# Router product ahead of the norm, experts of several items spread among the others, and a first item of its own

### What does this kernel compute?

```python
mixed = (gate_a * y_a + gate_b * y_b) @ w_out
x = x + gt1 * rmsnorm(mixed, g_post_mix)
h = rmsnorm(x, g_pre_ffn) * (1.0 + sc2) + sh2        # 256 x 1024

logits = h @ w_router + b_router                     # 256 x 32
top_v, top_i = top_k(logits, 4)
comb = one_hot_sum(top_i, softmax(top_v))            # 256 x 32, four weights a row
for e in range(32):                                  # w1[e] 1024 x 2048, w2[e] 1024 x 1024
    a = clamped_swiglu(h @ w1[e] + b1[e])
    y = y + comb[:, e:e + 1] * (a @ w2[e] + b2[e])
x = x + gt2 * rmsnorm(y, g_post_ffn)
```

### What does the change do?

Four things are done together.

- The router works on rows that are not yet normed: `x * gain` is transposed and multiplied by the router's weights, and the logits are scaled by the row's inverse norm afterwards. What the shift row adds to the logits is multiplied out apart, during the projection of the attention output, and added to the router's bias. The normed `h2` is made after the transposes.
- The square root of each norm is taken by ScalarE; before, VectorE found the inverse root by integer arithmetic and Newton steps. The transposes of the first tile run ahead of the last output product.
- The experts are sorted by keys, with expert 0 first: those of more than one item are spaced evenly among those of one. Loads take their expert from `order_i`.
- Item 0 is written out ahead of the loop. The sorting products, the transposes of the combine weights, the tables and the biases of the second products are made between its products. It scatters nothing, and each later item scatters the one before it.

```diff
+            pe.wait_ge(b_gated, NT + 1)
+            for k in range(KD):
+                last = nc.tensor.matmul(bank(2)[:, k:k + 1], h2row[:, 0, k * P:(k + 1) * P], ident[:, 0:1],
+                                        start=True, stop=True)
+            last.then_inc(shift_turned, 1)
...
+                    if half == 1 and quarter == 0:
+                        pe.wait_ge(shift_copied, 1)
+                        product(bank(7)[0:E, KD:KD + 1], lambda k: wr[:, k, :], lambda k: shift_cols[:, k:k + 1], KD
+                                ).then_inc(shift_routed, 1)
...
             pe.wait_ge(tables_ready, 1)
-            for tt in range(NT):
-                route(tt)
+            turn_rows(0)
+            out_product(3, range(KD)).then_inc(out_done, 1)
+            route(0)
+            sum_tiles(0)
+            turn_rows(1)
+            route(1)
+            sum_tiles(1)
...
+            nc.tensor.matmul(bank(0)[0:E, 0:2], tri[0:E, 0:E], hot_cold[:, :], start=True, stop=True)
+            nc.tensor.matmul(bank(0)[0:E, 2:3], ones[0:E, 0:E], hot_cold[:, 1:2], start=True, stop=True)
+            nc.tensor.matmul(bank(0)[0:E, 3:4], ones[0:E, 0:E], hot_cold[:, 0:1], start=True, stop=True
+                             ).then_inc(rounds_summed, 1)
...
-            pe.wait_ge(combT_ready, 1)
-            pe.wait_ge(b2_loaded, 32)
-            pe.wait_ge(mixed_ready, 2 * NT)
-            for tt in range(NT):
-                second_biases(tt)
...
+            pe.wait_ge(pick_ready, 1)
+            pe.wait_ge(xe_ready, 1)
+            first_bias(0)
+            half_product(0, 0, 4, lambda kk: xe[:, kk, :], False, False,
+                         between=lambda i: (spread_keys, put_in_order)[i]())
+            half_product(1, 0, 4, lambda kk: xe[:, KH + kk, :], False, True,
+                         between=lambda i: (turn_weights, spread_tables)[i]())
+            pe.wait_ge(cp_ready, 1)
+            turn_selection(lambda tt, part: cp[:, tt, part, 0:1])
+            second_part_of_item(0, 0, True, biases_of_first_item)
+            last_item = pe.value_load(last_i[0:1, 0:1], min_val=E - 1, max_val=ITEMS - 2)
...
+            def take_root(count):
+                act.wait_ge(mean_ready, count + 1)
+                nc.scalar.activation(sq_root[:, :], root[:, 0, 0:1], ACT.Sqrt).then_inc(root_taken, 1)
...
+                    nc.vector.tensor_tensor(h2[:, tt, own], x[:, tt, own], h2row[:, 1, own], ALU.mult
+                                            ).then_inc(gained, 1)
...
+                    dve.wait_ge(h2_turned, 2 * tt + half + 1)
+                    dve.wait_ge(gained, 2 * tt + half + 1)
+                    nc.vector.scalar_tensor_tensor(h2[:, tt, own], h2[:, tt, own], st[:, 4 + tt:5 + tt],
+                                                   h2row[:, 0, own], ALU.mult, ALU.add).then_inc(h2_made, 1)
...
-                step(nc.vector.tensor_tensor(logit[:, tt, 0:E], bank(4 + 2 * tt)[:, P:P + E], br[:, :], ALU.add))
+                step(nc.vector.scalar_tensor_tensor(logit[:, tt, 0:E], bank(4 + 2 * tt)[:, P:P + E],
+                                                    st[:, 4 + tt:5 + tt], br[:, :], ALU.mult, ALU.add))
...
+            step(nc.vector.tensor_scalar(hot_cold[:, 0:1], rounds[:, :], 1.0, not_first, ALU.is_gt, ALU.mult))
+            nc.vector.tensor_tensor(hot_cold[:, 1:2], not_first, hot_cold[:, 0:1], ALU.subtract
+                                    ).then_inc(rounds_ready, 1)
...
+            step(nc.vector.tensor_scalar(keys[:, 0:2], bank(0)[0:E, 0:2], 2.0, 1.0, ALU.mult, ALU.add))
+            step(nc.vector.tensor_tensor(keys[:, 0:2], keys[:, 0:2], bank(0)[0:E, 2:4], ALU.mult))
+            step(nc.vector.tensor_tensor(keys[:, 0:2], keys[:, 0:2], hot_cold[:, :], ALU.mult))
+            step(nc.vector.tensor_scalar(keys[:, 2:3], keys[:, 0:1], keys[:, 1:2], float(E), ALU.add, ALU.mult))
+            step(nc.vector.tensor_tensor(keys[:, 2:3], keys[:, 2:3], own_id, ALU.add))
...
                 activate(0)
+                if first:
+                    item_tables()
...
-            with sp.Fori(1, E) as e:
-                freed = sp.value_load(free_i[0:1, bass.ds(e, 1)], min_val=1, max_val=UPI * ITEMS)
+            with sp.Fori(1, E) as at:
+                freed = sp.value_load(free_i[0:1, bass.ds(at, 1)], min_val=1, max_val=UPI * ITEMS)
+                e = sp.value_load(order_i[0:1, bass.ds(at, 1)], min_val=0, max_val=E - 1)
                 for j in range(UPI):
                     sp.wait_ge(unit_done, freed + j)
                     load_unit(e, j)
```

More of the change, by code:

```diff
@@ L74 @@
 C_ROWS = C_FREQ + HALF
-C_COLS = C_ROWS + P
+C_ID = C_ROWS + P
+C_COLS = C_ID + 2
 TILES = 4
@@ L381, in block_kernel @@
         mixed_ready = sem("mixed_ready")
+        mean_ready = sem("mean_ready")
+        root_taken = sem("root_taken")
         x2_half = sem("x2_half")
+        shift_turned = sem("shift_turned")
+        shift_copied = sem("shift_copied")
+        shift_routed = sem("shift_routed")
+        shift_spread = sem("shift_spread")
+        gained = sem("gained")
+        shift_added = sem("shift_added")
+        act_step = sem("act_step")
         x2_squared = sem("x2_squared")
@@ L856, in half_product @@
                     last.then_inc(unit_done, 1)
+                    if between is not None:
+                        between(i)
             def turn_activations(part):
@@ L877, in scatter @@
                     last.then_inc(scattered, 1)
-            pe.wait_ge(comb_ready, 1)
-            for tt in range(NT):
[L882 to L885, removed]
             pe.wait_ge(onehot_ready, 1)
             for half in range(2):
-                pe.wait_ge(h2_ready, NT * 2)
+                pe.wait_ge(h2_ready, NT + half + 1)
@@ new lines, in spread_keys, with put_in_order @@
+            def spread_keys():
+                pe.wait_ge(keys_ready, 1)
+                nc.tensor.matmul(bank(0)[0:E, E:2 * E], ones[0:E, 0:E], key_diag[:, :], start=True, stop=True
+                                 ).then_inc(keys_spread, 1)
+            def put_in_order():
+                pe.wait_ge(precedes_ready, 1)
+                nc.tensor.matmul(bank(0)[0:E, 2 * E:2 * E + 1], precedes[:, :], rounds[:, :], start=True, stop=True)
+                nc.tensor.matmul(bank(0)[0:E, 2 * E + 1:2 * E + 2], precedes[:, :], ones[0:E, 0:1], start=True, stop=True
+                                 ).then_inc(ordered, 1)
@@ new lines, in turn_weights, with spread_tables @@
+            def turn_weights():
+                pe.wait_ge(comb_ready, 1)
+                for tt in range(NT):
+                    for half in range(2):
+                        last = nc.tensor.matmul(bank(1)[half * E:(half + 1) * E, tt * P:(tt + 1) * P], comb[:, tt, :], ident,
+                                                start=True, stop=True)
+                last.then_inc(comb_turned, 1)
+            def spread_tables():
+                pe.wait_ge(before_ready, 1)
+                nc.tensor.matmul(bank(2)[:, 0:3 * ITEMS + 1 + 2 * E], ones[0:E, :], before_n[:, :],
+                                 start=True, stop=True).then_inc(before_done, 1)
@@ L897, in second_biases, with turn_selection @@
                                      start=True, stop=False, skip_group_check=True)
-            pe.wait_ge(combT_ready, 1)
-            pe.wait_ge(b2_loaded, 32)
-            pe.wait_ge(mixed_ready, 2 * NT)
-            for tt in range(NT):
-                second_biases(tt)
[L905 to L920, removed]
+            def turn_selection(weights):
                 for tt in range(NT):
@@ L950, in item, with biases_of_first_item @@
                 pe.wait_ge(aT_ready, n * 2 + 2)
-                half_product(5, e, 6, lambda kk: hidden(KH + kk), False, True)
-            with pe.Fori(0, last_item) as n:
+                half_product(5, at, 6, lambda kk: hidden(KH + kk), False, True)
+            def biases_of_first_item():
+                pe.wait_ge(combT_ready, 1)
+                pe.wait_ge(b2_loaded, 32)
+                pe.wait_ge(items_ready, 1)
+                for tt in range(NT):
+                    second_biases(tt)
+            pe.wait_ge(pick_ready, 1)
[9 more added lines that the diff above has]
+            last_item = pe.value_load(last_i[0:1, 0:1], min_val=E - 1, max_val=ITEMS - 2)
+            def item(n, ahead):
+                e = pe.value_load(item_e_i[0:1, bass.ds(n, 1)], min_val=0, max_val=E - 1)
+                at = pe.value_load(item_at_i[0:1, bass.ds(n, 1)], min_val=0, max_val=E - 1)
+                pe.wait_ge(pick_ready, n + 1)
+                pe.wait_ge(xe_ready, n + 1)
+                first_bias(0)
+                half_product(0, at, 4, lambda kk: xe[:, kk, :], False, False)
+                half_product(1, at, 4, lambda kk: xe[:, KH + kk, :], False, True)
+                pe.wait_ge(ye_lo_ready, n)
+                pe.wait_ge(sel_ready, n)
+                scatter(False)
```

(89 more changed lines are left out.)

237 lines of the change are left out of this document (132 added, 105 removed).

### What does the profiler show before the change?

The page is one execution under the profiler, slowest core; times in us unless marked ns, Lnnn a source line. Parts: engine busy times, 40 slices in busy tenths (PEclk is TensorE's granted clock), DMA queues, the critical chain, the costliest instruction groups (busy, mean ns, idle before and its releaser), DMA issues.

```text
span 1377.0 us, 20215 instructions
## 1 busy us (share of the span) xinstructions
PE 1236.1 (90%) x7507; PEld 535.6 (39%) x7508; DVE 367.1 (27%) x904; ACT 306.0 (22%) x644; POOL 29.8 (2%) x27
## 2 busy tenths in 40 slices
PE   4898999978999888888899999999888888888996
PEld 1775676634433222322243343433222322232342
DVE  2544577573121111111112112112111111111113
ACT  1434465221211111111121121121111111111111
POOL 0007000000000000000000000000000000000000
PEclk8899999988999999999999999999999999999998
DMA  8989733660799999999989974999999999999794
GB/s 328 370 290 341 283 128 130 225 206 1 286 409 410 410 410 410 410 409 410 410 305 410 410 287 177 411 410 410 410 410 409 410 409 410 410 410 410 289 410 186
DMA packets 138016, 470.40 MB, mean 342 GB/s; under 512 B 9021, under 2 KB 9610, under 8 KB 137866
## 3 DMA queue, kind: packets, MB, share of 16 engines
q1 hardware_dynamic: 137466, 468.41, 87.5%
q10 hardware_dynamic: 528, 1.70, 0.3%
HBM read 469.04 MB, written 1.05 MB: 341 GB/s over the span
## 4 chain that ended last, share of the span: by engine, by line
PE 41%; DMA 32%; SPq 19%; DVE 4%; issue 3%; ACT 1%; DVEq 0%; ACTq 0%
DMA ring<-in_w_exp_dram 28%; PE ps L840 23%; SPq L473 18%; PE pss L603 2%; PE pss L605 2%; PE pss L604 2%; DMA ring<-in_w_ada_dram 2%; PE ps L832 2%; DMA ring<-in_w_in_dram 1%; PE pss L871 1%; PE ps L603 1%; PE pss L770 1%; PE ps L605 1%; PE ps L604 1%; DMA qk<-in_g_post_ffn_dram 1%
## 5 line engine op out<-in xcount | busy, mean ns | idle before, releaser
L840 PE MATMUL ps<-ring,xe 128*64 128x512 f32 x2368 | 546.8, 598 | 53.2 <-DMA ring<-in_w_exp_dram 50.6
L840 PEld LDWEIGHTS ps<-ring,xe 128*64 128x64 f32 x2368 | 156.9, 136 | 383.1 <-issue 228.5
L840 PE MATMUL ps<-ring,aT 128*64 128x512 f32 x1184 | 274.4, 598 | 27.0 <-DMA ring<-in_w_exp_dram 26.5
L1592 DVE TENSOR_SCALAR zg<-ps 128x256 f32<-128x256 f32 x74 | 31.4, 425 | 514.9 <-PE ps L840 514.9
L840 PEld LDWEIGHTS ps<-ring,aT 128*64 128x64 f32 x1184 | 79.7, 136 | 188.4 <-issue 142.7
L1148 ACT ACTIVATE sg<-zg 128x256 f32<-128x256 f32 x74 | 30.9, 417 | 410.0 <-DVE zg L1592 410.0
L1611 DVE SCALAR_TENSOR_TENSOR ye_lo<-ps,wslot,ye_hi 128x512 fp32r<-128x512 f32 x37 | 27.8, 751 | 320.6 <-ACT ye_hi L1169 320.6
L964 ACT ACTIVATE aT<-ps 128x256 f32<-128x256 f32 x74 | 28.4, 383 | 282.8 <-PE ps L862 282.8
L1267 DVE TENSOR_TENSOR p_lo<-ring,p_hi 128x1024 fp32r<-128x1024 f32 x52 | 68.3, 1322 | 56.4 <-ACT p_hi L964 56.2
L603 PE MATMUL pss<-p_hi,hT_hi 128*128 128x512 f32 x144 | 59.5, 413 | 10.5 <-DVE p_lo L1267 10.5
L964 ACT ACTIVATE p_hi<-ring 128x1024 fp32r<-128x1024 f32 x52 | 54.5, 1060 | 59.2 <-PE pss L605 33.8
(11 more groups left out here) (231 smaller groups left out, 896.3 us busy)
## 6 DMA issues: line engine op xcount, KB each, us to landing
ring<-in_w_exp_dram SPq DMA_DIRECT2D x384, 1024.0 KB, 18.2
ring<-in_w_ada_dram SPq DMA_DIRECT2D x12, 2048.0 KB, 10.3
ring<-in_w_in_dram SPq DMA_DIRECT2D x11, 2048.0 KB, 11.1
ring<-in_w_proj_a_dram SPq DMA_DIRECT2D x2, 2048.0 KB, 8.5
ring<-in_w_out_dram SPq DMA_DIRECT2D x2, 2048.0 KB, 8.3
ring<-in_w_proj_b_dram SPq DMA_DIRECT2D x1, 2048.0 KB, 7.4
x<-in_x_dram SPq DMA_DIRECT2D x2, 512.0 KB, 10.1
gt<-in_b_ada_dram SPq DMA_DIRECT2D x2, 512.0 KB, 12.2
```

The lines of the kernel that those rows point to most:

```text
L840: last = nc.tensor.matmul(bank(b)[tile * SLOTS:(tile + 1) * SLOTS, :], lhs, rhs[:, cols + tile * COLS:cols + (tile + 1) * COLS], start=sta ...
```

### How fast was the old version?

| | us |
|---|---|
| kernel before, median of 3 runs | 1378.27 (1378.13 to 1378.68) |
| the profiled execution's own time | 1378.9 |
| its span in the profile | 1377.0 |
| PE busy (share of the span) | 1236.1 (90%) |
| DVE busy | 367.1 (27%) |
| ACT busy | 306.0 (22%) |
| DMA queue q1, share of 16 engines | 87.5% |
| chain that ended last: PE, DMA, SyncE's queue | 41%, 32%, 19% |

### What was predicted before the run?

Bounds: the weight stream at 410 GB/s, dipping at experts with two items, and before it the boundary where the stream stands still. 1378.3 - 10.8 (spread) - 6.0 (boundary) = 1361.5 us, range 1355.5 to 1367.

### Did it help?

Change in run time: -1.2%.

The changed kernel took 1361.72 us (median of 4 runs, 1358.87 to 1363.49) against 1378.2 us before; the ratio is 0.9881, with a 95% interval of 0.9865 to 0.9898. Its profiled execution took 1360.9 us, with a span of 1359.1 us against 1377.0. The prediction was 1361.5 us.

The account below looks back on a forecast made before the run.

Parts of the forecast that it names:

- the boundary: Stretch before the expert stage, where the weight stream stands still: item starts some 8.5 us earlier, net gain 6 us.
- The dips of the weight stream: Expert stage: four doubled experts besides expert 0, spread among single ones, cost 38 instead of 48.8 us, 10.8 less.
- the deep dip: Expert stage: the 19.5 us dip, read as the second of two neighbouring doubled experts, met while TensorE is behind.
- worst case: Expert stage: doubled experts come before TensorE catches up, 19.5 us each, 78 instead of 48.8, about 1401 us; slower given 0.02.
- from the new rows of x to the logits: Boundary, second tile: this stretch falls from 11.75 us to an estimated 7 to 8 us.
- from there to item 0: Boundary, logits to first item's bias product: 11.3 us becomes about 8, without tables, combine weights and second biases ahead.
- the shift's products and copies: Boundary, ahead of the output product: the shift's products and ScalarE copies cost about 0.8 us.
- the rows: Boundary, before the stretch from the second tile's new rows to its logits: 1 us gained.
- The item: First expert item, 25.1 us before: biases and small table products inside, less the dropped dummy scatter, make it about 1.7 longer.
- The clock: Around the boundary: a granted clock of 0.8 may eat one or two us if it rises later in the item.

### Why was the prediction right, and where two of its terms were not?

The forecast was 1361.5 us, the time is 1361.72, against 1378.2 before. **The main cause is the order of the experts.** With the order 0 to 31 put back alone, the kernel took 1374.11 us: 12.4 of the 16.5 us gained, 9.5 us of idle stream and 3.2 us at the end in the profiles. The rest is the boundary, the stretch between the attention output and the first expert items, in which the weight stream stands still.

**The dips of the weight stream.** Forecast: four doubled experts spread evenly cost 38 us of idle stream instead of 48.8, the sum of the four dips. Measured, with the small shortfalls of the other slices: 39.6 instead of 49.1, 9.5 us gained where 10.8 were forecast. The reading of the deep dip was right. An expert's weights take 30.7 us to load, an item 25.1 us of TensorE, and nothing comes free during the first of two items. If TensorE is behind the stream, a doubled expert (one with two items) costs 2 x 25.1 - 30.7 = 19.5 us; if it has caught up, it costs about 10 (8.5 to 11.1 measured), and it gains on the stream by 5.6 us with each single expert. With the same four experts in a row the stream idled 78.7 us and the kernel took 1398.08 us. The forecast's worst case, 78 us of idle and 1401 us, was thus a real one; the even spacing keeps clear of it with seven single experts between two doubled ones.

**The end.** The forecast had no term for it, and this is the step that failed: it took the gain of the order to be the dips alone. Before, only two single experts followed the last doubled one, and TensorE was still behind when the last weights landed; now three follow, and it has caught up. From the last load's issue to the last product it was 24.1 us and is 20.9: 3.2 us. With the doubled experts one place later, and only two singles behind them, it was 24.1 us again and the kernel took 1364.5 us. From these figures an estimate: after a doubled expert TensorE is about 2 x 5.6 + 3.2 = 14.4 us behind, so two single experts are too few to catch up and three are enough.

**The boundary.** Forecast: item 0, the first piece of expert work, starts 8.5 us earlier and lasts 1.7 us longer, and 0.8 us is lost ahead of it: 6.0 net. Measured: it starts 9.9 us earlier (all steps ahead of it counted) and lasts 4.5 us longer, and the stream restarts 5.3 us earlier. Of this 1.7 us are chance, a lead that the profiled execution had some 75 us before item 0, ahead of everything that was changed. So the start gained 8.2 us where 8.5 less 0.8 were forecast, and its steps were sized well: from the new rows of x to the logits it takes 7.2 us where 7 to 8 were forecast, and from there to item 0 7.8 where 8 were; the shift's products and copies cost 1.5 us instead of 0.8, and the rows came 1.6 us sooner after the output products instead of 1. The item is the term that was mis-sized, by 2.8 us, and the change brought the restart forward by 3.6 us instead of 6.0. The 4.5 us are 1.9 for the biases of the second products, 1.9 for the small products and their drains between the item's own, 1.8 for the clock, less 1.1 for the scatter left out. The clock was not in the sum; the forecast named it only beside it, as one or two us that might be lost. Before, the granted clock was 0.50 until 320 us and the item came behind biases that took 2 us, at the full clock; in the profile of the changed kernel it starts with the clock at 0.50, and its first eight products take 3.52 us instead of 1.9. The low stretch was not removed, the item moved to its edge. Whether it falls inside is chance: in the profiles of the three kernels that differ only in the order of the experts the clock had risen by then, the first half of the item took 9.5 us instead of 11.3, and the stream restarted 1.8 us earlier, counted from the last step that all have in common.

**What each part of the boundary is worth.** With the norm before the router again, and the first tile's transposes behind the last output product, the kernel took 1366.14 us (4.4 us more); in the profile 2.6 us of this lie in the boundary. With all tables, the sort and the biases made ahead of item 0 it took 1370.5 us (8.8 us more); in the profile, 6.4 us in the boundary. These two are more than the boundary's 3.6 us together, since sorting lengthened the chain that the second one hides: from the mask of the chosen experts to item 0 it is 10.3 us before, 17.7 with the sort on the path, and 6.7 with it beside the products. Making the tables beside item 0 is what pays for the sort. The forecast had this the right way round, off the path and into the item, and put too little on the item. What the square roots on ScalarE are worth by themselves was not run.

So that the gain came out within 0.3 us of the forecast (16.5 us against 16.8) is luck, as the errors cancel: 3.2 us missed at the end, against 1.3 us too much for the dips and 2.4 us too much for the boundary. That the profiled spans differ by more, 17.9 us, is the 1.7 us of lead. The mechanisms of the two main terms, dips and boundary, were right.

### What carries over to other kernels?

When a stream of weights feeds work of unequal length, price each long piece by whether the engine has caught up with the stream when it comes: here 19.5 us or about 10 for the same expert. Spread the long pieces, and leave enough short ones after the last, or the backlog is paid at the end. A reordering that depends on the data needs its tables made beside work that does not need them; put on the path here, together with the other tables and the biases, they cost 8.8 us, against the 12.4 us that the order won. And before the gain of a step is read from two profiles, measure from an instruction that both have ahead of the change: here the starting points differ by up to 2.8 us, as much as some of the effects looked for.

### What did the hardware show unexpectedly?

The granted clock at the start of item 0 differs between executions that have done the same work up to there. The first half of the item took 11.3 us in the changed kernel's profile and 9.5 us in the profiles of three kernels with another order. Their edits touch one or two instructions of VectorE that run about when item 0 begins, and nothing ahead of them. From the sixteen transposes to the restart of the stream it was 108.3 us in the one and 106.4, 106.5 and 106.5 in the others, so a difference of 1.8 us in the clock's rise goes through in full. Whether it explains the spread of the times was not isolated. The changed kernel's four executions spread over 4.6 us; the kernel before spread over 1.8 us in its first four executions and over 6.5 in 13 others (1373.48 to 1379.94), so the change did not bring the spread. A lower mean clock goes with a longer span only roughly (0.988 with 1356.9 us, 0.982 with 1360.9, in the changed kernel).

ScalarE loaded its function table in every pass of the item loop before, and no longer does:

```profile
L1155 ACT ACT_TABLE_LOAD x36 | 46.2, 1283 | 1.2 <-issue 0.6
```

```profile
L1260 ACT ACT_TABLE_LOAD x1 | 1.3, 1283 | 0.0
```

With item 0 written out ahead of the loop, its sigmoid comes before the loop and one load serves all items; that this is the reason was not tested apart, but all seven kernels with item 0 written out have the one load. These loads take 44.9 us less of ScalarE's time, and nothing was gained by it: ScalarE is idle most of an item, and the rest in the sum above is the same. The Trainium skill, page "ScalarE: Activation LUTs", section "Table sets: the hidden batching unit", advises to batch functions by table set and puts a switch at about 2.7 us. In these traces a load takes 1.28 us, and a switch hardly more: at 307.14 us one begins 0.02 us behind an activation, and the next activation starts 0.02 us behind it. The change adds a switch to the square root, which stands at 271.7 us in ScalarE's idle time, and those to the exponential (307.14 us) and the sigmoid (314.09 us) were not what TensorE waited for.
